# A pipelined tail with work on GpSimd, and a third expert weight buffer, in a one-core diffusion block

**Profile.** One profiled execution on the slowest core, in us unless ns is written; L12 is line 12 of the kernel. 1 busy time (PEld: TensorE's weight loads), 2 busy tenths in 40 slices (PEclk: granted clock), 3 DMA queues, 4 the chain that ended last, 5 costly groups with the idle time before them and its releaser, 6 DMA issues.

```text
span 1879.8 us, 47971 instructions
## 1 busy us (share of the span) xinstructions
PE 1459.7 (78%) x19736; PEld 1079.3 (57%) x19737; DVE 746.6 (40%) x1838; ACT 600.7 (32%) x1439; POOL 232.6 (12%) x413
## 2 busy tenths in 40 slices
PE   4999999969998488899898466737878766667880
PEld 2655566458887377777776243425656555445660
DVE  3000060135664476767775545441212212111226
ACT  3000024645555455556554022111212211111223
POOL 1000000021110332323330000010101101000112
PEclk9999998979999799999999777759989979777995
DMA  9433307100000000000000300346895999999984
GB/s 354 123 123 130 132 10 263 39 12 18 8 2 1 7 2 2 2 12 3 2 15 8 157 23 11 146 165 223 343 402 216 392 408 400 411 406 401 400 312 173
DMA packets 87159, 294.08 MB, mean 156 GB/s; under 512 B 20504, under 2 KB 33560, under 8 KB 78715
## 3 DMA queue, kind: packets, MB, share of 16 engines
q1 hardware_dynamic: 80270, 272.56, 38.0%
q0 software_dynamic: 4176, 12.72, 2.0%
q10 hardware_dynamic: 2592, 7.08, 1.1%
HBM read 269.27 MB, written 23.07 MB: 156 GB/s over the span
## 4 chain that ended last, share of the span: by engine, by line
PE 32%; DMA 14%; DVE 11%; issue 5%; ACT 2%; DVEq 0%; ACTq 0%; POOL 0%; SPq 0%; POOLq 0%
DMA ring<-in_expert_up 7%; PE ps L1062 7%; PE ps L1074 4%; PE ps L1012 4%; DMA fm<-in_expert_up 3%; PE ps L603 3%; PE ps L612 2%; PE ps L818 2%; PE ps L1045 2%; PE ps L856 1%; DMA hT<-in_expert_down 1%; DMA x<-in_x_sample 1%; DVE ring L1794 1%; PE ps L866 1%; PE ps L1021 1%
## 5 line engine op out<-in xcount | busy, mean ns | idle before, releaser
L527 PE MATMUL ps<-hT,ring 128*128 128x320 f32 x704 | 196.4, 438 | 8.4 <-ACT hT L1274 5.5
L527 PEld LDWEIGHTS ps<-hT,ring 128*128 128x128 f32 x704 | 134.9, 193 | 76.2 <-issue 18.4
L1361 ACT COPY ring<-ps 64x256 f32<-64x256 f32 x300 | 110.1, 367 | 193.4 <-PE ps L603 189.8
L1639 ACT ACT_TABLE_LOAD x54 | 69.3, 1283 | 301.9 <-DVE vz L2224 301.9
L1062 PE MATMUL ps<-fm,vz 128*32 128x128 f32 x3456 | 120.6, 304 | 49.9 <-DMA fm<-in_expert_gate 19.7
L1062 PE MATMUL ps<-ring,vz 128*32 128x128 f32 x3456 | 114.2, 295 | 56.2 <-issue 26.9
L2224 DVE COPY vz<-ps 32x256 f32<-32x256 f32 x216 | 90.3, 418 | 155.6 <-PE ps L1074 150.6
L1062 PEld LDWEIGHTS ps<-fm,vz 128*32 128x32 f32 x3456 | 108.6, 123 | 66.9 <-DMA fm<-in_expert_gate 23.4
L1062 PEld LDWEIGHTS ps<-ring,vz 128*32 128x32 f32 x3456 | 103.6, 119 | 74.1 <-issue 36.8
L1794 DVE COPY_PREDICATED ring<-tab,ps 128x256 f32<-128x256 int32 x150 | 66.8, 445 | 174.1 <-PE ps L612 174.1
L603 PE MATMUL ps<-ring 128*64 128x64 f32 x2400 | 105.6, 233 | 15.6 <-DVE ring L1794 6.0
(11 more groups left out here) (373 smaller groups left out, 2497.3 us busy)
## 6 DMA issues: line engine op xcount, KB each, us to landing
fm<-in_expert_gate SPq DMA_DIRECT2D x16, 2048.0 KB, 17.3
fm<-in_expert_up SPq DMA_DIRECT2D x16, 2048.0 KB, 21.7
hT<-in_expert_down SPq DMA_DIRECT2D x16, 2048.0 KB, 23.4
ring<-in_expert_gate SPq DMA_DIRECT2D x16, 2048.0 KB, 17.3
ring<-in_expert_up SPq DMA_DIRECT2D x16, 2048.0 KB, 21.1
fm<-in_expert_down SPq DMA_DIRECT2D x16, 2048.0 KB, 23.4
x<-in_ada_w SPq DMA_DIRECT2D x8, 2048.0 KB, 11.0
ring<-in_w_in SPq DMA_DIRECT2D x7, 2048.0 KB, 8.0
```

Source lines behind the costliest of these rows:

```text
L527: m = nc.tensor.matmul(ps[2 * (job % 2) + g][:, 0:HALF], ring[:, u, k, P * ct:P * (ct + 1)], hT[:, k, HALF * g:HALF * (g + 1)], start=k == ...
L1361: then(nc.scalar.copy(r_y[rows, :, rows], ps[0][rows, 0:256].rearrange("p (s n) -> p s n", n=RD)), f"y{k}_{it}")
L1639: nc.scalar.activation(e_h[p], ps[2 + p][:, 0:P], ACT.Silu).then_inc(*S.tick("silu"))
```

**Old kernel.**

| what | value |
|---|---|
| median of 3 runs | 1883.65 us |
| the profiled execution's own time | 1881.62 us |
| its span in the profile | 1879.8 us |
| TensorE matmuls, busy | 1459.7 us (78%) |
| VectorE, ScalarE, GpSimd, busy | 746.6, 600.7, 232.6 us |
| mean granted TensorE clock (share of full speed) | 0.886 |
| HBM read | 269.27 MB |
| tail, from the first projection to the ranks | 1064.8 to 1243.5 us |
| expert blocks on TensorE, first to last matmul | 1265.7 to 1836.2 us |

**Task.**

```python
def token_mixers(h, lp, s_rwkv0, s_gdn0, n_rows):
    ...                         # projections and the two scans
    # rwkv7_group ends with: out = (group_norm(y_scan) + bonus) * gate
    # gdn_group ends with:   o = rms_norm(o, gdn_norm_g) * silu(z)
    out = jnp.concatenate([o_r, o_g], -1) @ lp['w_out']
    return out, s_r, s_g

def hier_moe(h, lp):
    # softmax over 4 groups, the best group; of its 8 experts the best two
    # each token goes to two of 32 experts:
    def expert_block(args):
        xi, e = args
        return (jax.nn.silu(xi @ wg[e]) * (xi @ wu[e])) @ wd[e]   # 1024 -> 512 -> 1024
    ...

def block(x, cond, lp, s_rwkv0, s_gdn0, n_rows):
    ...
    mix, s_r, s_g = token_mixers(h, lp, s_rwkv0, s_gdn0, n_rows)
    x = x + g1 * mix
    h = rms_norm(x, lp['norm2_g']) * (1.0 + sc2) + sh2
    x = x + g2 * hier_moe(h, lp)
    return x, s_r, s_g
```

**Change tried.** The tail is split into smaller steps whose order on each engine runs over tiles: TensorE does the projection of tile t, then the transposes and router of tile t-1; VectorE does the router's choice of tile t-2 beside the norms of t+1. Five elementwise operations of a tile move from VectorE to GpSimd, and mixed rows are written back into `v_tm` and `z_tm`. The wait for the second load of x moves behind the first projection. In the expert stage there are three buffers; the third is made of seven pieces that are free by then, so its gate and up come in two transfers each and its down in four. TensorE has six block bodies and three tests for each block; the buffer is the expert modulo 3.

```diff
-HOMES = 2
+HOMES = 3
...
+        e_pieces = [[[fmf[:, 5120:9216]], [fmf[:, 9216:13312]], [hTf[:, 0:4096]]],
+                    [[ringf[:, 0:4096]], [ringf[:, 4096:8192]], [fmf[:, 0:4096]]],
+                    [[modf[:, 0:3072], hTf[:, 4096:5120]], [modf[:, 4096:7168], fmf[:, 4096:5120]],
+                     [vf_[:, 3072:4096], vf_[:, 4096:5120], tab[:, T_BLK:T_BLK + D], bias_row[:, :]]]]
...
+            for part in range(3):
+                load(0, part, 0)
             keep_rows(NT - 2)
...
+            sp.wait_ge(*s_oT.pe.at(f"mix{NT - 1}1"))
+            load(1, 0, 1)
+            load(1, 1, 1)
             keep_rows(NT - 1)
...
+            load(1, 2, 1)
+            load(2, 0, 2)
+            load(2, 1, 2)
+            sp.wait_ge(*s_route.pe.at("rank"))
+            sp.wait_ge(*s_route.dve.at("eb"))
+            load(2, 2, 2)
...
             with sp.Fori(1, NE // HOMES) as i:
                 for u in range(HOMES):
+                    next_load(u, i * HOMES + u)
+            for e in range(NE // HOMES * HOMES, NE):
+                next_load(e % HOMES, e)
...
+            oT_pe(0)
+            for t in range(NT):
+                if t + 1 < NT:
+                    yT_pe(t + 1)
+                pe.wait_ge(*s_oT.act.at(f"oT{t}1"))
+                mix_pe(t, 0)
+                if t + 1 < NT:
+                    gate_pe(t + 1)
+                mix_pe(t, 1)
+                if t:
+                    h2T_pe(t - 1)
+                if t + 1 < NT:
+                    oT_pe(t + 1)
+                if t:
+                    logits_pe(t - 1)
+            h2T_pe(NT - 1)
+            logits_pe(NT - 1)
...
-                    home = pe.snap((expert & 1) + (expert >> 5) * 2)
-                    loads = pe.snap((expert >> 1) * 16 + 16)
-                    with pe.If(home < 1):
-                        block_pe(i, b, p, 0, loads)
-                    pe.end_ifs()
-                    other = pe.snap(((expert + 1) & 1) + (expert >> 5) * 2)
-                    with pe.If(other < 1):
-                        block_pe(i, b, p, 1, loads)
-                    pe.end_ifs()
+                    third = pe.snap((expert * 171) >> 9)
+                    home = pe.snap(expert - third * 3 + (expert >> 5) * 2)
+                    loads = pe.snap(third * 16 + 16)
+                    for u in range(HOMES):
+                        with pe.If(home < 1 if u == 0 else (home & u) > 0):
+                            block_pe(i, b, p, u, loads)
+                        pe.end_ifs()
...
+            for t in range(NT):
+                S.begin(t)
+                pool.wait_ge(*s_mix.dve.at("sum", t))
+                yg = y_g[:, t, :]
+                nc.gpsimd.tensor_tensor(tz, yg, yg, ALU.mult).then_inc(*S.tick("gsq"))
+                if t:
+                    pool.wait_ge(*s_mix.dve.at("gn", t - 1))
+                nc.gpsimd.tensor_tensor(by_head(tv, RD), by_head(v_tm[:, t, :], RD), bonus[:, t, :].unsqueeze(2).to_broadcast([P, RH, RD]), ALU.mult).then_inc(*S.tick("vb"))
+                pool.wait_ge(*s_mix.dve.at("rs", t))
+                nc.gpsimd.tensor_tensor(by_head(tz, GD), by_head(yg, GD), t_st[:, 24:28].unsqueeze(2).to_broadcast([P, GH, GD]), ALU.mult).then_inc(*S.tick())
+                pool.wait_ge(*S.so_far())
+                nc.gpsimd.tensor_tensor(by_head(tz, GD), by_head(tz, GD), gng.unsqueeze(1).to_broadcast([P, GH, GD]), ALU.mult).then_inc(*S.tick())
+                pool.wait_ge(*S.so_far())
+                nc.gpsimd.tensor_tensor(z_tm[:, t, :], tz, z_tm[:, t, :], ALU.mult).then_inc(*S.tick("oz"))
+                pool.wait_ge(*S.so_far())
...
+            for t in range(NT):
+                if t + 1 < NT:
+                    mix_dve(t + 1, 0)
+                if t >= 2:
+                    pick_dve(t - 2)
+                if t == 0:
+                    dve.wait_ge(x_again, 32)
+                x2_dve(t, 0)
+                if t + 1 < NT:
+                    mix_dve(t + 1, 1)
+                x2_dve(t, 1)
+                h2_dve(t)
+            pick_dve(NT - 2)
+            pick_dve(NT - 1)
```

More of the change, by code:

```diff
@@ L231, in program, with e_slice @@
         fmf, modf = flat(fm[:, :, :]), modk[:, :, :, :].rearrange("p c b n -> p (c b n)")
-        e_home = [(fmf[:, 5120:9216], fmf[:, 9216:13312], hTf[:, 0:4096]), (ringf[:, 0:4096], ringf[:, 4096:8192], fmf[:, 0:4096])]
-        e_w = [tuple(h.rearrange("p (k n) -> p k n", n=n) for h, n in zip(homes, (FE, FE, D))) for homes in e_home]
-        vf_, zf_ = v_tm[:, :, :].rearrange("p t n -> p (t n)"), z_tm[:, :, :].rearrange("p t n -> p (t n)")
+        vf_ = vzf
+        e_pieces = [[[fmf[:, 5120:9216]], [fmf[:, 9216:13312]], [hTf[:, 0:4096]]],
+                    [[ringf[:, 0:4096]], [ringf[:, 4096:8192]], [fmf[:, 0:4096]]],
+                    [[modf[:, 0:3072], hTf[:, 4096:5120]], [modf[:, 4096:7168], fmf[:, 4096:5120]],
+                     [vf_[:, 3072:4096], vf_[:, 4096:5120], tab[:, T_BLK:T_BLK + D], bias_row[:, :]]]]
+        def e_slice(u, part, k):
+            width = (FE, FE, D)[part]
+            for piece in e_pieces[u][part]:
+                if k * width < piece.shape[-1]:
+                    return piece[:, k * width:(k + 1) * width]
+                k -= piece.shape[-1] // width
         e_x = [vf_[0:BT, D * u:D * (u + 1)].rearrange("s (q k) -> s k q", k=KD) for u in range(2)]
@@ L237, in program @@
         e_xT = [vf_[:, 2 * D + 256 * u:2 * D + 256 * (u + 1)].rearrange("p (k n) -> p k n", n=BT) for u in range(2)]
[L238 to L244, removed]
+        e_y = [vf_[BT:2 * BT, D * u:D * (u + 1)] for u in range(2)]
+        e_h = [vf_[:, 2560 + P * u:2560 + P * (u + 1)] for u in range(2)]
+        e_hT = [vf_[:, 2816 + P * u:2816 + P * (u + 1)].rearrange("p (n s) -> p n s", s=BT) for u in range(2)]
+        big_count = tab[:, T_LVL:T_LVL + NE * THRS].rearrange("p (e m) -> p e m", m=THRS)
+        big_block = bias_row[:, :].rearrange("p (b e) -> p b e", e=NE)
+        in_block = fmf[:, 13312:13312 + 2 * NT * NB].rearrange("p (c b) -> p c b", b=NB)
+        in_row, ebf = scr[:, 2, 0:2 * NT * BT].rearrange("p (c s) -> p c s", s=BT), scr[:, 2, 480:480 + NB]
+        slotm = scr[:, 2, 320:320 + NT * NE].rearrange("p (t e) -> p t e", e=NE)
+        last_norm = scrf[:, 0:D]
         h2d = nc.dram_tensor("h2_rows", (TOK, D), F32).ap()
@@ L431, in keep_rows, with load @@
                 sp.dma_start(h2d[P * t:P * (t + 1), :], h2).then_inc(h2_out, 16)
+            def load(u, part, e):
+                src = down_dram[:, e] if part == 2 else w_dram[part][:, e, :]
+                at = 0
+                for piece in e_pieces[u][part]:
+                    w = piece.shape[-1]
+                    if part == 2:
+                        dst, from_ = piece.rearrange("p (h n) -> p h n", n=D), src[:, at // D:(at + w) // D, :]
+                    else:
+                        dst, from_ = piece, src[:, at:at + w]
+                    sp.dma_start(dst, from_).then_inc((ga_in, up_in, dn_in)[part][u], 16)
+                    at += w
@@ L433, in _ @@
             for t in range(NT - 2):
                 keep_rows(t)
[L435 to L438, removed]
+            sp.wait_ge(*s_mix.dve.at("gn", NT - 1))
+            sp.wait_ge(*s_mix.pool.at("oz", NT - 1))
+            for part in range(3):
+                load(0, part, 0)
@@ L439, in _ @@
             keep_rows(NT - 2)
[L440 to L443, removed]
+            sp.wait_ge(*s_oT.pe.at(f"mix{NT - 1}1"))
+            load(1, 0, 1)
+            load(1, 1, 1)
             keep_rows(NT - 1)
-            sp.wait_ge(*s_tail.pe.at("logits", NT - 1))
+            sp.wait_ge(*s_oT.pe.at(f"logits{NT - 1}"))
@@ L446, in _, with next_load @@
             sp.wait_ge(h2_out, 16 * NT)
-            sp.dma_start(e_w[1][2], down_dram[:, 1]).then_inc(dn_in[1], 16)
-            sp.wait_ge(*s_route.dve.at("pend"))
+            load(1, 2, 1)
[4 more added lines that the diff above has]
+            load(2, 2, 2)
+            sp.dma_start(last_norm, A["final_norm_g"].partition_broadcast(P)).then_inc(fin_in, 16)
+            def next_load(u, e):
+                ended = sp.value_load(pend_i[0:1, bass.ds(e - HOMES, 1)], min_val=1, max_val=2 * PAIRS - 1)
+                for part in range(3):
+                    sp.wait_ge(*s_moe.pe.at(("gate", "up", "down")[part], ended, 1))
+                    at = 0
+                    for piece in e_pieces[u][part]:
+                        w = piece.shape[-1]
+                        if part == 2:
+                            dst, from_ = piece.rearrange("p (h n) -> p h n", n=D), down_dram[:, bass.ds(e, 1), at // D:(at + w) // D, :].rearrange("p e h n -> p (e h) n")
+                        else:
+                            dst, from_ = piece, w_dram[part][:, bass.ds(e, 1), at:at + w].rearrange("p e n -> p (e n)")
+                        sp.dma_start(dst, from_).then_inc((ga_in, up_in, dn_in)[part][u], 16)
+                        at += w
@@ L450, in _ @@
```

(186 more changed lines are left out.)

94 lines of the change are left out of this document (42 added, 52 removed).

**Forecast.** The prediction took TensorE to bound the tail, and weight transfers (experts with one block) or TensorE (two to five blocks) the expert stage. 1884 less 43 for the tail and 35 for the expert stage gave about 1806 us, range 1772 to 1845.

**After the run.** Slower: a run takes 43.9% more time than it did.

The changed kernel takes 2710.03 us, the median of four runs (2707.32 to 2710.92), beside 1882.9 us before (the median of four runs, one of them taken with these): 1.4389 times as long, with a 95% interval of 1.4358 to 1.4421. It is slower by 827 us, and far outside the range that was given.

The account below looks back on a forecast made before the run.

Parts of the forecast that it names:

- The step that failed: Expert stage: 10 us given back for code waits at first entries into two more bodies and a third test per block.
- The rival: Expert stage: six bodies no longer stay where TensorE fetches code, 6 us more per block, about 2060 us; chance 0.09 for slower.
- 43 us: Tail: next tile's mix under the chain, five operations to GpSimd, TensorE the limit at 27 us a tile; 43 us less.
- The third buffer's 45 us: Expert stage: a third weight buffer lets loads run one expert further ahead; about 45 us less.
- the loads at 15.5 us an expert: Expert stage: 6.3 MB of weights per expert at 406 GB/s take 15.5 us; thirty experts 466 us instead of about 540.

**Why the prediction was wrong.**

- **The main cause: the code of the loop.** With three weight buffers TensorE's loop over the expert blocks has six bodies instead of four, about 2100 instructions instead of 1400, and every pass fetches its code again: 381 more packets of 16.4 KB on the instruction queue, in 36 passes. With four bodies no instruction packet moved from 1300 to 1830 us, while blocks ran. Waits of TensorE for nothing that the profile shows, ahead of the blocks' first products, add up to 685 us with six bodies and to 40 with four. It was shown from three sides. Two bodies that are never entered, added to the kernel before with its two buffers, made it take 2770.3 us instead of 1881.3. The changed kernel with three buffers and six bodies that each leave out three of eight steps of the first products took 1807.7 us, with no instruction packet from 1250 us to the last block. Two buffers with the new tail and whole bodies took 1825.1 us.

- **The step that failed** is the one that gave back only 10 us for code: a first entry into a block body could cost a wait like the one of 7.6 us before the third block, two more bodies add such entries, and a third test stands before each block. It took the wait for a cost of first entries, on the assumption that six bodies would stay in place as four do. The waits came back in every pass instead, 645 us more over the blocks and 250 us after them. The profile of before could not say so: it showed that four stay, and nothing on how much more would. The count of instructions in the loop, which goes up by half, was left out of the sum. The Trainium skill (Runtime: NRT & Kernel Launch, Instruction fetch mechanics) states that TensorE's instruction memory holds 2048 instructions and is filled in blocks of 16 KiB, and that a taken branch to a target outside of the current window of two such blocks stalls on a fetch. The packets of 16.4 KB agree; by the figure of 2048 a loop of 1400 could have stayed and one of 2100 could not. The window of two blocks does not agree: the loop of 1400, longer than five blocks of 256 instructions, ran without a packet. Nor is 2048 a safe bound, as a loop of about 1900 instructions was fetched again too (2590.8 us).

- **The rival was the right one, with a chance of 0.09 and too small a price.** That six bodies no longer stay in place was put at 6 us a block and 2060 us in all. (Its own figures give a little else: 8.4 and 6 us are 14.4 a block, not 14.8, and 1884 less 43 plus 229 is 2070.) TensorE waited 645 us more over 54 blocks, 12 us a block. The price was read from a single wait of 7.6 us; in the changed kernel the waits ahead of the second block of a pass are 8 us on average, and those ahead of the first, where the loop has gone back to its start, 17 us. It also left out the passes that do no block.

- **The empty passes were not seen.** The loop runs 36 passes of two blocks, and these inputs fill 27. Before, the other nine cost nothing that shows. In the changed kernel they fetch the loop's code nine more times after the last block: with 27 passes it took 2460.4 us instead of 2710.0. So 250 of the 827 us lie behind the last block and its outputs, and the chain of waits doesn't show them, since no instruction that it counts runs there.

- **The tail came out a little better than forecast, though not by TensorE alone.** 43 us were expected of the order over tiles, with TensorE as the limit at 27 us a tile. Tiles took 26.2 and 27.3 us instead of 36.9, the first block started 55.4 us earlier, and with two buffers kept the kernel took 1825.1 us, 0.97 of before (0.9683 to 0.9716). But in the tile of 27.3 us TensorE was busy for 22.4 and stood for 4.5 in the chain of waits, which ran mostly through VectorE. That this chain takes about as long as TensorE's work was expected to is luck.

- **The third buffer's 45 us were not there.** The forecast had a third buffer keep the transfers going where they pause with two. With code that stays in place and shortened blocks, three buffers took 1807.7 us and two took 1812.2, with overlapping intervals. The sum had put the loads at 15.5 us an expert, from the weights alone; at a full share of the transfers they took 16.5. And the loads were already at that limit from 1400 us on with two buffers, so that a third can only fill the pauses before; from 1250 to 1400 us it raised the rate from 318 to 326 GB/s. What it would be worth with whole blocks and code that fits was not tried. In the run with two buffers and whole blocks the DMA share was 0.89 and 0.83 from 1250 to 1400 us and 1.01 from there to 1700, so that filling these pauses would give some 22 us, by an estimate from these shares.

**What to carry to other kernels.**

Before adding bodies to a loop, count the instructions of the loop on the engine that runs it, and look at the packets of the instruction queue in the stretch where the loop runs: none there means that its code stays in place, and one addition can turn that into a fetch in every pass. The loss shows as idle time put down to "issue", with nearly the same busy time and the same bytes of data, and passes that do no work pay it as well. When transfers set the pace, a further buffer is worth no more than the pauses of the transfers with the buffers that are there.

**What was not expected of the hardware.**

- The fetches of a pass are more than the loop is long. An empty pass of the changed kernel cost 10.9 packets of 16.4 KB, 179 KB (98 packets in nine passes). The Trainium skill (Runtime: NRT & Kernel Launch, What's in a NEFF) calls TensorE's instructions raw and of 64 bytes each; by that, 2100 of them would be 134 KB, an estimate, and lie in nine packets at least. So some one or two packets a pass seem to be brought and dropped; no run shows which.
- VectorE slows down while GpSimd works on the same tile. In the tail of the changed kernel, groups of VectorE and of GpSimd (count, busy us, mean ns):

```profile
L2186 DVE TENSOR_TENSOR fm<-fm 128x512 f32<-128x512 f32 x4 | 6.5, 1637 | 0.1
...
L2184 DVE TENSOR_TENSOR fm<-fm,scr 128x512 f32<-128x512 f32 x4 | 2.8, 692 | 0.1
...
L2190 DVE TENSOR_TENSOR vz<-fm,ps 128x512 f32<-128x512 f32 x4 | 2.7, 687 | 0.1
```

```profile
L1295 POOL TENSOR_TENSOR fm<-fm 128x512 f32<-128x512 f32 x4 | 6.4, 1593 | 0.3
```

The operation of line 2186 has the shape of the one of line 2184 shortly ahead, which starts before GpSimd does, and takes 1637 ns instead of 692. In the kernel before, where GpSimd does not work in the tail, the same addition took 692 too (its line 2084). The one of line 2190, with one input from PSUM and after GpSimd is done, takes 687. The Trainium skill (SBUF — State Buffer, SBUF: two separate sides) states that a VectorE operation with two SBUF inputs and a GpSimd operation lock each other out of a shared pair of ports. The times agree with it, as if the two took turns; GpSimd's operations of this shape take 1.54 to 1.60 us there and 1.04 elsewhere in the tile. No run took GpSimd's work away from the new tail to test it. It costs some 2.6 us a tile on VectorE (1.41, 1.64 and 1.64 instead of 0.69 us each), and the chain of waits of the tile runs through these three operations.
